# Low parts of 48 half weight tiles computed by GpSimdE instead of VectorE, between the last token block and the feed-forward part

## The chip, the cores and the metric

One Trainium2 chip, all 8 cores, each running the same program on its own data. The metric is the device time of the slowest core in microseconds (us). Every core computes the states over all 2048 tokens and the output for its own 256 tokens (`OWN`), so nothing is exchanged between cores.

## What is computed

One layer of a streaming encoder on x of 2048 x 1024 in float32. Cut to what matters:

```python
h = modulate(rmsnorm(x, norm_mix_w), shift_a, scale_a)
proj = h @ w_in                       # retention and gated-delta heads, 4 + 4
mixed = token_mix(proj, ...)          # chunkwise recurrences, head norms, silu gates
x = x + gate_a * (mixed @ w_out)
h = modulate(rmsnorm(x, norm_mlp_w), shift_m, scale_m)
x = x + gate_m * (square(relu(h @ w_ff1)) @ w_ff2)
return rmsnorm(x, norm_final_w)
```

## The kernel before

Every dense product is made in two parts per operand for accuracy: a value is split into a high part (rounded to the matmul's format) and a low part (the rest), and TensorE multiplies high by high, high by low and low by high (lines 559 to 561). A weight tile is 1024 x 128; it is loaded whole into one of three buffers `raw` and split in two halves of 128 x 512. ScalarE (ACT) makes the high part of a half (`hi`, L897), and the low part is `raw` minus that high part: on VectorE (`lo`, L1664) or on GpSimdE (POOL in the profile; `lo`, L1871). The halves lie in six slots of `w2`. High and low part of a half are made `LEAD` = 3 halves ahead of the half that TensorE works on, and each engine issues them at the same place of the program, in its `dense(d)`.

`TILES` lists the weight tiles in order: 64 for the four token blocks (`PROJ`, 16 windows of 4), 16 for the core's own tokens (`OWNP`), 8 for the output projection (`OUT`), and 64 for the feed-forward part (`FF1`, `FF2`), so a half has an index `local` from 0 to 303. Halves 32 to 127 are `fetched`: they were split for the first token block, saved to memory, and come back already split. Which engine makes a low part is told by the list `LO_DVE`, by half: GpSimdE for halves 0 to 31, VectorE for 128 to 303.

The walk goes through windows `w` of 24 slots `s`. In each slot every engine's program places its dense steps, and steps of the recurrences of three earlier units beside them: `unit_*` (n = w-1), `whole_*` (n = w-2), `chain_*` and `state_dve` (n = w-3). Windows 16 to 18 hold the `OWNP` tiles, the end of the recurrences, the own queries (`rotate_own`, `own_conv`, `retention_*`) and the first two `OUT` tiles. Then come `delta_products(1)`, two more `OUT` tiles, `delta_turn(1)`, and with `summed_dense` the last four `OUT` tiles, each of whose eight pieces VectorE adds to `x1` (L1684), ACT squares (L960) and TensorE sums (L817). Every engine executes its own queue in order. On GpSimdE the queue also holds the powers (`delta_power` L1917, `own_power` L1921, L1899, L1947, L1950), a mask (L1908), a copy (L1911) and `mixed_low` (L1885), which the output projection waits for.

Names used below: L1412, L1418, L1420, L1444 to L1450 are steps of a unit on VectorE (an 8 x 8 inversion and a rotation); L1507 to L1512 rotate the own keys and queries; L1476 makes `rz` and L1484 the state, both for TensorE's L712, L715 and L718; L1597 to L1625 are sums and scales of the delta heads; L1367 is a gate.

What sets who does a low part and who waits for it:

```python
LO_DVE = [local >= 8 * UNITS for local in range(2 * len(TILES))]

def lo_ready(local):
    mine = [LO_DVE[i] for i in range(local + 1) if not fetched(i)]
    return ("w_lo_dve", mine.count(True)) if LO_DVE[local] else ("w_lo", mine.count(False))
```

TensorE waits for `lo_ready(local)` at a half's first matmul, and the queue of SyncE waits for it before it loads the `raw` buffer anew (L446).

Of the kernel before, what the change touches and what calls it, by code (L numbers as in the profile page):

```python
# [30 lines left out]
UNITS = NB * HEADS  # L31
# [38 lines left out]
def dense_plan():  # L70

    tiles, windows = [], []
    for w in range(WALK):
        if w < UNITS:
            new = [(PROJ, w, i, 0) for i in (GK, GV, RK, RV)]
        else:
            new = [(OWNP, h, i, 0) for h, i in OWN_ORDER[OWN_AT[w - UNITS]:OWN_AT[w - UNITS + 1]]]
            if w == WALK - 1:
                new += [(OUT, 0, y, 0) for y in range(FFG - FILL)]
        count = KT * len(new)  # L80
        windows.append((KT * len(tiles), [(s + 1) * count // SLOTS - s * count // SLOTS for s in range(SLOTS)]))
        tiles += new
    tiles += [(OUT, 0, y, 0) for y in range(FFG - FILL, FFG)]
    tiles += [(OUT, 1, y, 0) for y in range(FFG)]
    one = [[(FF1, 0, g, i) for i in range(FFG)] for g in range(NG)]
    two = [[(FF2, 0, g, i) for i in range(FFG)] for g in range(NG)]
    tiles += one[0]
    for g in range(1, NG):
        tiles += one[g] + two[g - 1]
    tiles += two[NG - 1]  # L90
    return tiles, windows


TILES, WINDOWS = dense_plan()
TILE_AT = {t: g for g, t in enumerate(TILES)}
FIRST_FILL, DELTA_OUT, FIRST_FF = (TILE_AT[t] for t in ((OUT, 0, FFG - FILL, 0), (OUT, 1, 0, 0), (FF1, 0, 0, 0)))
# [48 lines left out]
def fetched(local):  # L145

    return local // 2 in FETCHED
# [14 lines left out]
    return ADA_MOVES[local % HALVES] + sum(i < 2 * SAVED or fetched(i) for i in range(local % HALVES, local + 1, HALVES))  # L162


LO_DVE = [local >= 8 * UNITS for local in range(2 * len(TILES))]


def lo_ready(local):

    mine = [LO_DVE[i] for i in range(local + 1) if not fetched(i)]  # L170
    return ("w_lo_dve", mine.count(True)) if LO_DVE[local] else ("w_lo", mine.count(False))

# [53 lines left out]
def build(nc, w_all, w_gate, ada_first, ada_late, c_row, mod_par, par, masks, quad, rmask, xT, xo, rope, rope_own, real, out):  # L226
    ctx = ExitStack()
    with ctx:
# [1023 lines left out]
        def _(e):  # L1252
# [407 lines left out]
            def lo(local):  # L1660

                tile = raw_index(local // 2)
                e.wait_ge(S["w_hi"], split_index(local) + 1)
                e.tensor_tensor(w2[:, 1, local % HALVES, :], raw[:, tile % NRAW, local % 2 * NT:(local % 2 + 1) * NT],  # L1664
                                w2[:, 0, local % HALVES, :].bitcast(F32), ALU.subtract).then_inc(S["w_lo_dve"], 1)

            def dense(d):
# [3 lines left out]
                ahead = 2 * g + k // 4 + LEAD  # L1671
                if k % 4 == 0 and ahead < 2 * len(TILES) and LO_DVE[ahead]:
                    lo(ahead)
# [192 lines left out]
        def _(e):  # L1866
            def lo(local):

                tile = raw_index(local // 2)
                e.wait_ge(S["w_hi"], split_index(local) + 1)  # L1870
                e.tensor_tensor(w2[:, 1, local % HALVES, :], raw[:, tile % NRAW, local % 2 * NT:(local % 2 + 1) * NT],  # L1871
                                w2[:, 0, local % HALVES, :].bitcast(F32), ALU.subtract).then_inc(S["w_lo"], 1)
# [15 lines left out]
            def dense(d):  # L1888
                g, k = divmod(d, KT)
                ahead = 2 * g + k // 4 + LEAD  # L1890
                if k % 4 == 0 and ahead < 2 * len(TILES) and not LO_DVE[ahead] and not fetched(ahead):
                    lo(ahead)
# [211 lines left out]
```

## Time and profile before

| | |
|---|---|
| median of 3 runs | 1010.23 us (1009.89 to 1017.43) |
| profiled execution | 1009.57 us |
| its span, slowest core | 1007.8 us |
| spans of the cores | 1005.0 to 1007.8 us |
| PE busy | 933.1 us, 93% |
| VectorE (DVE) busy | 689.3 us, 68% |
| ACT busy | 552.2 us, 55% |
| GpSimdE (POOL) busy | 112.6 us, 11% |
| DMA | 161.40 MB, mean 160 GB/s |

The span runs from the first to the last instruction of the slowest core. A share is an average over parts with different limits: TensorE is busy without a break in the feed-forward part and in the token blocks, and not in between, so what a change between them is worth is read from the stretch from 640 to 810 us alone.

### The profile page before, as it was taken

To read this page: it belongs to the slowest core of one execution; us is meant where nothing else is said; L and a number is where in the kernel's file an instruction comes from. 1 tells how busy PE (TensorE), PEld (TensorE's weight loads), DVE (VectorE), ACT (ScalarE), POOL (GpSimd) and SP (SyncE) were. 2 spreads that over 40 slices of the span, in tenths; PEclk is the share of its full clock that TensorE was granted. 3 is DMA by queue.
4 is the path that set the end of the run, shared out by engine and by line. 5 is a ranking of instruction groups with operands and counts; after the bars stand their busy time and mean duration, and the time that the engine had idled before them with its cause. 6 is when DMAs were issued, how large, how long until landed. Compare 5 with 4: busy or idle time off the path is not lost.

```text
span 1007.8 us, 17346 instructions; the slowest of 8 cores (1005.0 to 1007.8 us)
## 1 busy us (share of the span) xinstructions
PE 933.1 (93%) x6036; PEld 830.1 (82%) x6036; DVE 689.3 (68%) x1657; ACT 552.2 (55%) x1411; POOL 112.6 (11%) x98
## 2 busy tenths in 40 slices
PE   3798998999999999999999999989898799999996
PEld 2767777878888878788878888879797699999996
DVE  4855685866875776767577646568768577777774
ACT  2546667756456665644864554665344465555452
POOL 0343342000100000010000100110021000000000
PEclk9997999999999999999999999999999889999998
DMA  8996475756354446544444533112223345555552
GB/s 256 300 268 251 157 218 204 219 194 193 127 172 152 138 145 220 166 146 147 153 161 151 164 106 111 57 63 85 77 91 106 104 138 180 185 186 180 183 185 63
DMA packets 61255, 161.40 MB, mean 160 GB/s; under 512 B 5488, under 2 KB 6768, under 8 KB 60016
## 3 DMA queue, kind: packets, MB, share of 16 engines
q1 hardware_dynamic: 55840, 142.98, 44.7%
q10 hardware_dynamic: 5328, 17.30, 5.4%
q8 instruction: 49, 0.80, 0.3%
q14 instruction: 38, 0.31, 0.1%
HBM read 142.44 MB, written 17.83 MB: 159 GB/s over the span
## 4 chain that ended last, share of the span: by engine, by line
PE 50%; issue 25%; DVE 13%; ACT 9%; DMA 1%; POOL 0%; ACTq 0%; DVEq 0%; SPq 0%; POOLq 0%
PE acc L559 9%; PE acc L561 9%; PE acc L560 9%; PE pm L567 6%; PE pm L573 5%; ACT mixA L1022 2%; PE pm L578 2%; PE pm L715 1%; PE pm L712 1%; PE pm L718 1%; ACT mixB L1057 1%; DMA xb<-in_xT 1%; ACT hT L997 1%; PE pm L723 1%; ACT w L897 1%
## 5 line engine op out<-in xcount | busy, mean ns | idle before, releaser
L559 PE MATMUL acc<-hT,w 128*128 128x512 f32 (+2 forms) x960 | 357.3, 372 | 12.3 <-DVE hT L1855 4.7
L561 PE MATMUL acc<-hT,w 128*128 128x512 f32 (+2 forms) x960 | 331.3, 345 | 0.0
L560 PE MATMUL acc<-hT,w 128*128 128x512 f32 (+2 forms) x960 | 331.0, 345 | 0.0
L559 PEld LDWEIGHTS acc<-hT,w 128*128 128x128 f32 x960 | 185.8, 194 | 29.8 <-issue 6.4
L561 PEld LDWEIGHTS acc<-hT,w 128*128 128x128 f32 x960 | 184.5, 192 | 22.9
L560 PEld LDWEIGHTS acc<-hT,w 128*128 128x128 f32 x960 | 186.0, 194 | 13.8 <-issue 0.7
L897 ACT ACTIVATE w<-raw 128x512 fp32r<-128x512 f32 x208 | 126.5, 623 | 30.1 <-DMA raw<-in_w_all 27.8
L1664 DVE TENSOR_TENSOR w<-raw,w 128x512 fp32r<-128x512 f32 x176 | 121.0, 692 | 26.0 <-ACT w L897 25.6
L573 PEld LDWEIGHTS pm<-compact,mixA 128*128 128x128 f32 x512 | 65.5, 191 | 10.7 <-DVE compact L1432 3.9
L1360 DVE SCALAR_TENSOR_TENSOR yc<-pg,para,yc 128x512 f32<-128x512 f32 x96 | 73.6, 767 | 0.4
L559 PE MATMUL acc<-hid,w 128*128 128x256 f32 x256 | 72.9, 285 | 0.1
L560 PE MATMUL acc<-hid,w 128*128 128x256 f32 x256 | 72.4, 283 | 0.0
L561 PE MATMUL acc<-hid,w 128*128 128x256 f32 x256 | 72.4, 283 | 0.0
L1484 DVE SCALAR_TENSOR_TENSOR states<-states,eg,pm 128x128 f32<-128x128 f32 x52 | 18.0, 346 | 76.3 <-PE pm L718 76.1
L573 PE MATMUL pm<-compact,mixA 128*128 128x32 f32 x512 | 64.1, 269 | 2.3 <-DVE compact L1429 2.3
L1101 ACT ACTIVATE rz<-pm,small 128x128 f32<-128x128 f32 x56 | 21.0, 375 | 65.4 <-PE pm L715 65.0
L567 PE MATMUL pm<-mixA,X 128*128 128x128 f32 x384 | 52.7, 281 | 0.3 <-ACT X L1093 0.3
L1871 POOL TENSOR_TENSOR w<-raw,w 128x512 fp32r<-128x512 f32 x32 | 43.5, 1366 | 78.4 <-ACT w L897 78.4
L567 PEld LDWEIGHTS pm<-mixA,X 128*128 128x128 f32 x384 | 49.6, 194 | 2.8 <-ACT X L1093 0.5
L1899 POOL TENSOR_TENSOR small<-small 128x4 f32<-128x4 f32 x16 | 16.1, 1007 | 303.6 <-DVE small L1382 303.6
L1012 ACT ACTIVATE gsums<-consts,gparts 128x128 fp32r<-128x128 f32 x128 | 39.1, 391 | 19.3 <-DVE gparts L1348 19.3
L559 PEld LDWEIGHTS acc<-hid,w 128*128 128x128 f32 x256 | 49.1, 192 | 0.4 <-issue 0.2
(260 smaller groups left out, 1596.2 us busy)
## 6 DMA issues: line engine op xcount, KB each, us to landing
raw<-in_w_all SPq DMA_DIRECT2D x104, 512.0 KB, 3.4
w<-w_split SPq DMA_DIRECT2D x96, 512.0 KB, 4.1
w_split<-w SPq DMA_DIRECT2D x32, 512.0 KB, 5.9
late<-in_ada_late ACTq DMA_DIRECT2D x30, 512.0 KB, 4.5
xb<-in_xT SPq DMA_DIRECT2D x8, 1024.0 KB, 9.1
mixA<-in_ada_first SPq DMA_DIRECT2D x12, 512.0 KB, 7.3
mixB<-in_ada_first SPq DMA_DIRECT2D x4, 512.0 KB, 12.3
late<-in_ada_late SPq DMA_DIRECT2D x2, 512.0 KB, 8.1
```

Source lines behind the costliest of these rows:

```text
L559: e.matmul(bank, whi, x[:, 0, :], start=first, stop=False)
L560: e.matmul(bank, whi, x[:, 1, :], start=False, stop=False)
L561: m = e.matmul(bank, wlo, x[:, 0, :], start=False, stop=last)
L567: m = e.matmul(sub(bank, t), sub(lhs, t), sub(rhs, t), start=True, stop=True)
L573: m = e.matmul(qsub(bank, t), sub(lhs, t), rhs[:, t, :], start=True, stop=True)
L578: m = e.transpose(sub(bank, t), sub(x, t), ident)
L897: e.activation(w2[:, 0, local % HALVES, :], raw[:, tile % NRAW, local % 2 * NT:(local % 2 + 1) * NT], ACT.Copy).then_inc(S["w_hi"], 1)
L1012: ins = e.activation(sub(part, t), upper, ACT.Copy, scale=g)
L1101: e.activation(z_of(n, t), fTR, ACT.Copy, scale=bnk(n)[:, t:t + 1]).then_inc(S["z_ready"], 1)
L1360: ins = e.scalar_tensor_tensor(out=y, in0=pg[:, i, j:j + NT], scalar=cw[:, j:j + 1], in1=y, op0=ALU.mult, op1=ALU.add)
L1664: e.tensor_tensor(w2[:, 1, local % HALVES, :], raw[:, tile % NRAW, local % 2 * NT:(local % 2 + 1) * NT], w2[:, 0, local % HALVES, :].bitca ...
L1871: e.tensor_tensor(w2[:, 1, local % HALVES, :], raw[:, tile % NRAW, local % 2 * NT:(local % 2 + 1) * NT], w2[:, 0, local % HALVES, :].bitca ...
```

## The change

```diff
-LO_DVE = [local >= 8 * UNITS for local in range(2 * len(TILES))]
+LO_DVE = [local >= 2 * FIRST_FF for local in range(2 * len(TILES))]
```

`8 * UNITS` is 128. `FIRST_FF` is the index of the first feed-forward tile, 64 + 16 + 8 = 88, so the new bound is 176. The low parts of halves 128 to 175, which are 48 in number (`OWNP` and `OUT`), go from VectorE's queue to GpSimdE's, each at the same place of the program. The low parts of the feed-forward part stay on VectorE. TensorE's and ACT's instructions are the same as before; the semaphores that TensorE and SyncE wait on follow `lo_ready`.

VectorE's queue in window 16, at the inversion of the last unit and the rotation of the own keys (`rkown`), before:

```order
L1412 TENSOR_TENSOR mixA<-pm,mixB 128x512
L1664 TENSOR_TENSOR w<-raw,w 128x512
L1476 SCALAR_TENSOR_TENSOR rz<-pm,negc,vnat 128x128
L1444 SCALAR_TENSOR_TENSOR mixB<-pm,ropes 128x4x64
L1446 TENSOR_TENSOR mixB<-pm,ropes 128x4x64
L1447 TENSOR_TENSOR mixB<-pm,ropes 128x512
L1450 TENSOR_TENSOR mixB<-mixB 128x512
L1664 TENSOR_TENSOR w<-raw,w 128x512
L1507 TENSOR_TENSOR rsw<-rsw,ropeT 128x1024
L1418 TENSOR_TENSOR fold<-pm,fold 128x4x7
L1420 TENSOR_TENSOR fold<-fold 128x4x7
```

The same place with the change:

```order
L1412 TENSOR_TENSOR mixA<-pm,mixB 128x512
L1476 SCALAR_TENSOR_TENSOR rz<-pm,negc,vnat 128x128
L1444 SCALAR_TENSOR_TENSOR mixB<-pm,ropes 128x4x64
L1446 TENSOR_TENSOR mixB<-pm,ropes 128x4x64
L1447 TENSOR_TENSOR mixB<-pm,ropes 128x512
L1450 TENSOR_TENSOR mixB<-mixB 128x512
L1507 TENSOR_TENSOR rsw<-rsw,ropeT 128x1024
L1418 TENSOR_TENSOR fold<-pm,fold 128x4x7
L1420 TENSOR_TENSOR fold<-fold 128x4x7
```

The two low parts are gone and the rest keeps its order; `pm` lies in PSUM, the other names in SBUF.

GpSimdE's queue from window 16 to the feed-forward part, as one piece of the difference (rows with + are new):

```order
 L1908 TENSOR_TENSOR mixA<-mixA,consts 128x512
 L1911 COPY ykown<-yk 128x256
+L1871 TENSOR_TENSOR w<-raw,w 128x512 x15
 L1950 TENSOR_TENSOR small<-small 128x8
+L1871 TENSOR_TENSOR w<-raw,w 128x512 x4
 L1947 TENSOR_TENSOR small<-small 128x8
+L1871 TENSOR_TENSOR w<-raw,w 128x512 x5
 L1885 TENSOR_TENSOR hT<-mixB,hT 128x256 x4
+L1871 TENSOR_TENSOR w<-raw,w 128x512 x2
 L1917 TENSOR_TENSOR small<-small 128x2x3
+L1871 TENSOR_TENSOR w<-raw,w 128x512 x6
 L1885 TENSOR_TENSOR hT<-mixB,hT 128x256 x3
 L1917 TENSOR_TENSOR small<-small 128x2
+L1871 TENSOR_TENSOR w<-raw,w 128x512 x4
 L1885 TENSOR_TENSOR hT<-mixB,hT 128x256
+L1871 TENSOR_TENSOR w<-raw,w 128x512 x5
```

Between `L1908` and the first power 15 low parts now stand, and four stand between the second `L1917` (`delta_power(1)`) and the last `L1885` (`mixed_low(7)`).

VectorE's queue in the last four `OUT` tiles, before (the eviction L1684 and the low part take turns to the end) and then with the change:

```order
L1585 SCALAR_TENSOR_TENSOR mixB<-pm,para,xb 128x256
L1664 TENSOR_TENSOR w<-raw,w 128x512
L1684 SCALAR_TENSOR_TENSOR xb<-acc,small,xb 128x256
L1664 TENSOR_TENSOR w<-raw,w 128x512
L1684 SCALAR_TENSOR_TENSOR xb<-acc,small,xb 128x256
L1664 TENSOR_TENSOR w<-raw,w 128x512
L1684 SCALAR_TENSOR_TENSOR xb<-acc,small,xb 128x256
```

```order
L1585 SCALAR_TENSOR_TENSOR mixB<-pm,para,xb 128x256
L1684 SCALAR_TENSOR_TENSOR xb<-acc,small,xb 128x256 x5
L1664 TENSOR_TENSOR w<-raw,w 128x512
L1684 SCALAR_TENSOR_TENSOR xb<-acc,small,xb 128x256
L1664 TENSOR_TENSOR w<-raw,w 128x512
L1684 SCALAR_TENSOR_TENSOR xb<-acc,small,xb 128x256
L1664 TENSOR_TENSOR w<-raw,w 128x512
L1684 SCALAR_TENSOR_TENSOR xb<-acc,small,xb 128x256
```

Five of the eight evictions now follow one another, and the three low parts that are left are those of the first feed-forward halves, made three halves ahead.

## Rows read from the trace of the kernel before

**Rows 1.** Busy time by stretch: length, PE, PEld, DVE, ACT, POOL (x), clock, DMA, GB/s
```profile
686.10:689.70 3.60, 3.50 (x17) 3.51 (x17) 3.39 (x13) 0.00 (x0) 0.00 (x0) 0.53 0.00 0
...
830.00:980.00 150.00, 149.96 (x1250) 149.79 (x1249) 110.39 (x210) 79.76 (x158) 0.00 (x0) 1.00 0.59 183
```

**Rows 2.** Timeline, TensorE: start, us, instruction, [idle before <-releaser]
```profile
686.20 0.74 PE L712 MATMUL pm<-late,yk 128*128 128x128 f32 x2 [1.95 <-DVE late L1484]
...
707.50 0.49 PE L715 MATMUL pm<-rz,U 128*128 128x128 f32 x2 [1.79 <-DVE rz L1476]
...
731.94 2.05 PE L723 MATMUL pm<-th,ykown 128*128 128x128 f32 x16 [0.53 <-DVE th L1367]
...
750.91 1.58 PE L723 MATMUL pm<-late,th 128*128 128x128 f32 x12 [1.14 <-DVE states L1484]
...
759.76 0.49 PE L718 MATMUL pm<-rz,knat 128*128 128x128 f32 x2 [1.94 <-ACT rz L1101]
...
764.30 0.87 PE L735 MATMUL pm<-consts,mixA 128*128 128x128 f32 x6 [1.14 <-DVE mixA L1625]
...
779.38 0.28 PE L559 MATMUL acc<-hT,w 128*128 128x256 f32 x1
...
783.26 0.39 PE L559 MATMUL acc<-hT,w 128*128 128x256 f32 x1 [0.99 <-POOL hT L1885]
```

**Rows 3.** Busy time by stretch, of line L1664 (low parts on VectorE) alone
```profile
674.50:686.10 11.60, 2.05 (x3) 1.00 0.27 92
699.40:707.10 7.70, 1.33 (x2) 1.00 0.31 91
721.70:731.90 10.20, 2.65 (x4) 1.00 0.32 103
```

**Rows 4.** Timeline, VectorE: one low part and the step behind it
```profile
678.00 0.68 DVE L1664 TENSOR_TENSOR w<-raw,w 128x512 fp32r<-128x512 f32 x1
678.60 0.35 DVE L1476 SCALAR_TENSOR_TENSOR rz<-pm,negc,vnat 128x128 f32<-128x128 f32 x1
```

**Rows 5.** The page's costliest groups (mean ns), and line L1871's durations
```profile
L1664 DVE TENSOR_TENSOR w<-raw,w 128x512 fp32r<-128x512 f32 x176 | 121.0, 692 | 26.0 <-ACT w L897 25.6
...
L1871 POOL TENSOR_TENSOR w<-raw,w 128x512 fp32r<-128x512 f32 x32 | 43.5, 1366 | 78.4 <-ACT w L897 78.4
...
L1871 POOL TENSOR_TENSOR w<-raw,w x32: 1267/1290/2248, 28.3 to 179.8; 128x512 fp32r<-128x512 f32 x32
```

**Rows 6.** Timelines of GpSimdE and VectorE where a low part of GpSimdE overlaps
```profile
133.86 1.82 POOL L1871 TENSOR_TENSOR w<-raw,w 128x512 fp32r<-128x512 f32 x1
...
134.66 1.06 DVE L1420 TENSOR_TENSOR fold<-fold 128x28 f32<-128x28 f32 x1
...
135.97 0.18 DVE L1420 TENSOR_TENSOR fold<-fold 128x24 f32<-128x24 f32 x1
```

**Rows 7.** Timeline, ACT: first and last of four high parts, 677 to 684 us
```profile
677.02 0.65 ACT L897 ACTIVATE w<-raw 128x512 fp32r<-128x512 f32 x1
...
683.12 0.62 ACT L897 ACTIVATE w<-raw 128x512 fp32r<-128x512 f32 x1
```

**Rows 8.** Timeline, GpSimdE: the two powers of the delta heads and `mixed_low(7)`
```profile
761.73 1.32 POOL L1917 TENSOR_TENSOR small<-small 128x6 f32<-128x6 f32 x1 [8.60 <-DVE small L1615]
...
776.82 1.07 POOL L1917 TENSOR_TENSOR small<-small 128x2 f32<-128x2 f32 x1 [1.28 <-DVE small L1615]
782.48 0.73 POOL L1885 TENSOR_TENSOR hT<-mixB,hT 128x256 fp32r<-128x256 f32 x1 [4.59 <-ACT hT L1112]
```

**Rows 9.** Timelines of TensorE and VectorE in the last `OUT` tiles
```profile
790.35 0.51 PE L817 MATMUL pm<-consts,mixB 128*128 128x2 f32 x4
...
791.73 0.69 DVE L1664 TENSOR_TENSOR w<-raw,w 128x512 fp32r<-128x512 f32 x1 [1.00 <-ACT w L897]
792.34 0.48 DVE L1684 SCALAR_TENSOR_TENSOR xb<-acc,small,xb 128x256 f32<-128x256 f32 x1
...
798.62 0.47 DVE L1684 SCALAR_TENSOR_TENSOR xb<-acc,small,xb 128x256 f32<-128x256 f32 x1
```

## The prediction

> **What bounds the kernel now.** I read the stretches first. From 830 to 980 us, the feed-forward part, TensorE is busy 149.96 of 150 us [rows 1]; nothing that the change touches can shorten that. The 48 half tiles that change hands lie before it, from 650 to 792 us. There TensorE does stop, and its timeline says for what: for the state update L1484 (1.95 us before 686.20), for `rz` L1476 (1.79 before 707.50), for `th` L1367 (0.53), for L1484 again (1.14), for ACT (1.94), for L1625 (1.14), and for GpSimdE's `hT` (0.99 before 783.26) [rows 2]. Five of these seven end on VectorE, whose queue holds the low parts L1664 among its own steps: 3, 2 and 4 of them in three stretches that end in a stall [rows 3]. So the low parts are partly on the path that sets the end.
>
> **What is removed.** 48 instructions L1664 leave VectorE. One holds its queue for 0.60 us: the one at 678.00 is followed by `rz` at 678.60 [rows 4]. All together 29 us, but only those ahead of a stall count: 3 x 0.6 = 1.8 us ahead of 686.20, 2 x 0.6 = 1.2 us ahead of 707.50.
>
> **What is added.** The same 48 on GpSimdE, 1.29 us each by the median of the 32 that GpSimdE makes now (mean 1.36, against 0.69 on VectorE [rows 5]); 48 x 1.29 = 62 us in a stretch of 142 us, so GpSimdE is less than half full. The price lies elsewhere. At 133.86 a GpSimdE low part starts while VectorE runs; it lasts 1.82 instead of 1.29 us, and VectorE's L1420, whose inputs both lie in SBUF, takes 1.06 us at 134.66 and 0.18 at 135.97 [rows 6]. That is 0.88 us of waiting until GpSimdE ends (133.86 + 1.82 = 135.68). So one low part on GpSimdE costs VectorE between nothing (its next steps read PSUM) and 1.29 us (it arrives just behind). I take 1.1, between 0.88 and 1.29, where VectorE's queue is full and the steps have two SBUF inputs.
>
> The Trainium skill says the same on its page SBUF — State Buffer, section "Who interferes with whom": a VectorE instruction with two SBUF inputs and a GpSimdE instruction that reads SBUF exclude each other for the whole instruction, while one with a single SBUF input does not take part. By that rule alone each low part costs up to its full length, and by a view of independent engines it costs nothing; rows 6 side with the rule.
>
> **The sum, stretch by stretch.**
> - A, 674.5 to 686.1. VectorE is full. Removed 1.8 us. Added: the high parts that end from 677.7 to 683.7 are four [rows 7], and GpSimdE does theirs only after L1908, which waits for L1412 and is ahead of them in its queue (the order shown above). The steps L1418 and L1420 alternate there, L1418 reads PSUM and lets GpSimdE in, L1420 then waits. 4 x 1.1 = 4.4. Net +2.6 (bounds: -1.8 with no waiting; 4 x 1.29 - 1.8 = +3.4).
> - B, 699.4 to 707.1. Removed 1.2, two low parts of GpSimdE added at 1.1. Net +1.0 (-1.2 to +1.4).
> - C, ahead of 731.94. Four low parts leave [rows 3], but TensorE's stall for L1367 is 0.53: -0.5 (0 to -0.5; L1573 and L1567 in between are reductions of one input).
> - D, ahead of 750.91. Two low parts are on the path of the stall of 1.14, between a tanh, L1367, L1585 (PSUM) and L1484; GpSimdE is hardly in its way: -1.1 (0 to -1.1).
> - E, 755 to 764.3. The low part ahead of L1597 goes (-1.0 at the stall of 1.94). But right behind `delta_power(0)` on GpSimdE (761.73, 1.32 us [rows 8]) two low parts are ready, and L1621 and L1625, which need its result, have SBUF inputs: +1.29 for the first. Net +0.2 (-1.6 to +1.6; the upper end has a second low part in front of L1625).
> - F, 776 to 783.3. `delta_power(1)` ends at 776.82 + 1.07 = 777.89. Now four low parts stand between it and `mixed_low(7)`: 777.89 + 4 x 1.29 + 0.73 = 783.78, where the row has 782.48 + 0.73 = 783.21 [rows 8]. TensorE waits for that at 783.26 [rows 2]: +0.6, and I add 0.3 for L1625 being held in between: +0.9 (0 to +1.6).
> - G, the second half of the output projection. VectorE's evictions L1684 come every 2.09 us ((798.62 - 792.34) / 3), because each stands behind a low part, that behind a high part on ACT, and that behind the square of the eviction before. TensorE had ended the fifth of its eight pieces by 790.35, and VectorE took it up at 792.34: 1.94 us late [rows 9]. Without low parts in front that lateness goes. For the last three pieces the low parts stay on VectorE (they belong to the feed-forward part), so the pace of 2.09 stays from there: 790.4 + 3 x 2.09 = 796.7 for the last eviction instead of 798.62. -1.9 (bounds: 0, if GpSimdE is late with F; -1.9).
> - TensorE's clock. After the stall at 686.20 the granted clock is 0.53 for 3.6 us [rows 1], near 1.2 GHz, which costs 3.6 x 0.47 = 1.7 us. With a stall of about 4.6 us in A it lasts somewhat longer, and the stall at 707.50, after which nothing was lost, grows to about 2.8 us. I put +0.8 on both together (bounds: -1.7, when the stall in A goes; +2.3 with a second such stretch and a longer first).
>
> Sum: 2.6 + 1.0 - 0.5 - 1.1 + 0.2 + 0.9 - 1.9 + 0.8 = +2.0 us. Against the profiled execution, 1009.57 us (span 1007.8), that gives 1011.6. The median of the runs, 1010.23, is 0.7 above that execution, so by the median it would be 1012.2; I keep 1011.6. This is a change of 0.2%, which a measurement of this kernel can hardly tell from none: about 1% either way is what it tells.
>
> **The rivals.**
> 1. Faster, 0.34. The mechanism is the relief of VectorE's queue with little waiting for SBUF. For it: most steps of VectorE in D and G read PSUM, and ACT's high parts, not VectorE, release many of the low parts. Against it: rows 6. It decides in A and B: below 0.6 us per low part there, VectorE gains. With a wait of 0.3 us, A is 4 x 0.3 - 1.8 = -0.6 and B -0.6, without the clock's term and with F at 0.6: -0.6 - 0.6 - 0.5 - 1.1 + 0.2 + 0.6 - 1.9 = -3.9, time 1005.7. With every bound at its low end (-1.8 - 1.2 - 0.5 - 1.1 - 1.6 + 0 - 1.9 - 1.7 = -9.8) 999.8.
> 2. Slower by more than the sum, 0.13. Every low part blocks in full (A +3.4, B +1.4, E +1.6, F +1.6) and the clock falls in two places (+2.3), with C and D at 0 and G at -1.9: +8.4, time 1018.0. For it: the pair of rows 6, at a wait of 0.88 us for one low part. Against: GpSimdE gets in only when VectorE leaves a gap, and VectorE is idle between the stretches. The rule named above from the Trainium skill's page SBUF — State Buffer speaks for this rival.
> 3. TensorE waits for the low parts themselves, because GpSimdE takes twice as long: 0.03. The tightest place is the first piece behind `delta_power(1)`: its low part ends at 777.89 + 1.29 = 779.2 and TensorE takes it at 779.38 [rows 2]; elsewhere a low part is made three half tiles ahead. If it is late by one more low part there, +1.3, time 1012.9. That the lead is lost everywhere would need GpSimdE to be full, which 62 of 142 us excludes.
>
> **How the numbers follow.** My forecast (net between -1 and +5 us) has 0.5, the rivals 0.34, 0.13 and 0.03. The range runs from 1004.5 (most of rival 1) to 1017.0 (most of rival 2). Faster by over 1%, below 999.5 on the profiled execution, needs all low bounds at once: 0.03. Slower by over 1%, above 1019.7, needs more than all the high ones: 0.03. Within 1%: 0.94.
>
> **What would show it.** In the changed kernel's profile: L1664 x128 and L1871 x80; L1420 and L1507 between 678 and 690 us with single executions of 1 us and more; the stall before L712 in A longer than 1.95 us (forecast 4.6), with a stretch of half clock behind it; the stall before L715 in B near 2.8 us; the stalls of D gone; `mixed_low(7)` released by low parts of GpSimdE; evictions L1684 at TensorE's own pace of about 1.9 us, then three at 2.09; the feed-forward part as long as before. What would make the prediction wrong: L1420 and L1507 undisturbed in A, so that its stall shrinks instead, or a TensorE that waits for L1871.

## The result and the profile after

| | before | after |
|---|---|---|
| median of 20 runs each | 1011.43 us | 1013.88 us (1012.27 to 1029.05) |
| ratio after to before | | 1.0039, 95% interval 1.0025 to 1.0054 |
| median span of one undisturbed core | 1007.1 us | 1009.0 us |
| PE busy | 933.1 us | 949.3 us |
| VectorE busy | 689.3 us | 674.4 us |
| GpSimdE busy | 112.6 us | 178.0 us |

The change costs 3.9 us, 0.4% (2.5 to 5.5 by the interval). The span row takes the cores whose granted clock over the whole execution was above 0.965: 146 of after, and 222 of before from the later comparison of experiments 1, 2, 3 and 7, since no spans of before stand with this result. One core becomes 1.9 us slower (before's median is 1006.65 to 1007.1 in the three later comparisons, so up to 2.4). The metric is the slowest of eight. Where all eight cores are above 0.965, the slowest lies 2.4 us above the median core in after and 1.2 to 2.1 in before, which explains part of the step from 1.9 to 3.9; the rest stays open.

The profiled execution of after took 1022.18 us, because its cores 0 and 1 ran for 160 us at a clock of 0.79 (PE's 949.3 us are of core 0 and hold that stretch; on core 7 they are 931.5); such a stretch falls on some cores in many executions of every kernel here, so the stretches below are read on cores 7 and 2, and core medians leave such cores out.

The page of after: busy times, then two of the costliest groups (busy, mean ns | idle before, releaser).

```profile
PE 949.3 (93%) x6036; PEld 847.6 (83%) x6036; DVE 674.4 (66%) x1609; ACT 550.9 (54%) x1411; POOL 178.0 (17%) x146
...
L1871 POOL TENSOR_TENSOR w<-raw,w 128x512 fp32r<-128x512 f32 x80 | 110.9, 1396 | 148.8 <-ACT w L897 148.8
L1664 DVE TENSOR_TENSOR w<-raw,w 128x512 fp32r<-128x512 f32 x128 | 87.4, 687 | 7.7 <-ACT w L897 7.3
```

The change did what it says: L1664 x128, L1871 x80. 121.0 [rows 5] - 87.4 = 33.6 us of low parts left VectorE, yet its busy time fell by only 14.9. The other 18.7 us are VectorE steps that grew longer. GpSimdE gained 65.4 us.

Core 7 by stretch (length, PE, PEld, DVE, ACT, POOL busy (x), clock, DMA share, GB/s):

```profile
745.00:785.00 40.00, 34.40 (x285) 33.41 (x283) 22.67 (x45) 18.25 (x39) 31.05 (x28) 1.00 0.35 110
...
835.00:980.00 145.00, 145.00 (x1211) 145.00 (x1210) 106.93 (x203) 74.88 (x150) 0.00 (x0) 1.00 0.64 184
```

The feed-forward part is as full as before [rows 1]. GpSimdE is busy 31 of 40 us at 745 to 785, and no stall of TensorE on core 7 from 640 to 812 us ends on L1871.

The stalls of TensorE on core 7, to be held against [rows 2]:

```profile
678.73 0.49 PE L715 MATMUL pm<-rz,U 128*128 128x128 f32 x2 [0.37 <-DVE rz L1476]
...
688.31 0.80 PE L712 MATMUL pm<-late,yk 128*128 128x128 f32 x2 [4.34 <-DVE late L1484]
...
711.62 0.49 PE L715 MATMUL pm<-rz,U 128*128 128x128 f32 x2 [3.08 <-DVE rz L1476]
...
734.27 0.49 PE L715 MATMUL pm<-rz,U 128*128 128x128 f32 x2 [1.01 <-DVE rz L1476]
...
760.91 0.49 PE L718 MATMUL pm<-rz,knat 128*128 128x128 f32 x2 [0.87 <-ACT rz L1101]
...
766.91 0.87 PE L735 MATMUL pm<-consts,mixA 128*128 128x128 f32 x6 [3.16 <-DVE mixA L1625]
...
785.11 0.39 PE L559 MATMUL acc<-hT,w 128*128 128x256 f32 x1 [1.31 <-POOL hT L1885]
...
807.26 0.55 PE L559 MATMUL acc<-hT,w 128*128 128x256 f32 x1 [4.67 <-DVE hT L1855]
```

Three stalls grew: before L712 from 1.95 to 4.34, before L715 from 1.79 to 3.08, before L735 from 1.14 to 3.16. Others shrank or went: the 1.14 before 750.91 is gone, 1.94 became 0.87.

What stands behind the first, VectorE and then GpSimdE of core 7:

```profile
680.58 2.30 DVE L1507 TENSOR_TENSOR rsw<-rsw,ropeT 128x1024 f32<-128x1024 f32 x1
...
683.01 1.06 DVE L1420 TENSOR_TENSOR fold<-fold 128x28 f32<-128x28 f32 x1
...
684.32 0.97 DVE L1420 TENSOR_TENSOR fold<-fold 128x24 f32<-128x24 f32 x1
...
686.54 1.03 DVE L1420 TENSOR_TENSOR fold<-fold 128x20 f32<-128x20 f32 x1
...
687.82 0.17 DVE L1420 TENSOR_TENSOR fold<-fold 128x16 f32<-128x16 f32 x1
```

```profile
680.07 7.47 POOL L1871 TENSOR_TENSOR w<-raw,w 128x512 fp32r<-128x512 f32 x4
```

While GpSimdE runs its four low parts (680.07 to 687.54), four VectorE steps with two inputs in SBUF take 0.8 to 1.1 us longer, as many as there are low parts. Not every such step does: the second rotation, L1509 at 685.21, takes its usual 1.21 on this core (on cores 4 and 6, whose stall is 4.62, it takes 2.34). The first L1420 behind them takes 0.17 again. The four low parts last 7.47 us, not 4 x 1.29 = 5.16: GpSimdE waits too.

The second stall, GpSimdE and then VectorE:

```profile
706.50 2.20 POOL L1871 TENSOR_TENSOR w<-raw,w 128x512 fp32r<-128x512 f32 x1 [1.29 <-ACT w L897]
...
709.59 2.84 POOL L1871 TENSOR_TENSOR w<-raw,w 128x512 fp32r<-128x512 f32 x2 [0.89 <-ACT w L897]
```

```profile
704.54 1.76 DVE L1509 TENSOR_TENSOR pr<-pr,ropeT 128x1024 f32<-128x1024 f32 x1
...
707.48 1.38 DVE L1520 TENSOR_SCALAR yc<-pg,para 128x256 f32<-128x256 f32 x1
708.89 2.42 DVE L1523 SCALAR_TENSOR_TENSOR yc<-pg,para,yc 128x256 f32<-128x256 f32 x3
711.23 0.34 DVE L1476 SCALAR_TENSOR_TENSOR rz<-pm,negc,vnat 128x128 f32<-128x128 f32 x1
```

Undisturbed, on the same core, the three take 1.21, 0.35 and 1.53 us. They grew by 0.55, 1.03 and 0.89, together 2.47. Two low parts left (1.2). Net +1.27, and the stall grew by 1.29.

The third, before L735:

```profile
762.27 1.32 POOL L1917 TENSOR_TENSOR small<-small 128x6 f32<-128x6 f32 x1 [0.31 <-DVE small L1615]
763.56 2.48 POOL L1871 TENSOR_TENSOR w<-raw,w 128x512 fp32r<-128x512 f32 x2
```

```profile
763.62 1.22 DVE L1621 SCALAR_TENSOR_TENSOR small<-small 128x6 f32<-128x6 f32 x1 [1.18 <-POOL small L1917]
764.88 1.98 DVE L1625 TENSOR_TENSOR mixA<-mixA,small 128x768 f32<-128x768 f32 x1
```

L1621 is what waits for the power L1917. GpSimdE's next instruction, a low part, starts when the power ends, 0.06 us ahead of L1621, and L1621 takes 1.22 instead of 0.17. The second low part does the same to L1625: 1.98 instead of 0.96.

GpSimdE ahead of `mixed_low(7)`, to be held against [rows 8], and VectorE's evictions, against [rows 9]:

```profile
778.49 0.70 POOL L1917 TENSOR_TENSOR small<-small 128x2 f32<-128x2 f32 x1 [0.65 <-DVE small L1615]
779.16 5.21 POOL L1871 TENSOR_TENSOR w<-raw,w 128x512 fp32r<-128x512 f32 x4
784.33 0.72 POOL L1885 TENSOR_TENSOR hT<-mixB,hT 128x256 fp32r<-128x256 f32 x1
```

```profile
790.58 0.48 DVE L1684 SCALAR_TENSOR_TENSOR xb<-acc,small,xb 128x256 f32<-128x256 f32 x1 [1.40 <-PE acc L561]
792.46 0.48 DVE L1684 SCALAR_TENSOR_TENSOR xb<-acc,small,xb 128x256 f32<-128x256 f32 x1 [1.40 <-PE acc L561]
794.56 0.48 DVE L1684 SCALAR_TENSOR_TENSOR xb<-acc,small,xb 128x256 f32<-128x256 f32 x1
```

The evictions now wait for TensorE, 1.44 and then 1.88 us apart, up to the first one behind a low part, and come every 2.10 from there.

Last, TensorE's clock in the same execution: TensorE of core 2 by stretch (length, PE busy (x), clock, DMA share, GB/s), then where its way through the changed part begins and ends, the same two rows of core 7 of before, and core 0 of before by stretch.

```profile
684.00:688.00 4.00, 2.63 (x12) 0.57 0.28 109
688.00:692.00 4.00, 4.00 (x23) 0.58 0.00 0
...
708.00:712.00 4.00, 2.86 (x11) 0.55 0.48 160
712.00:716.00 4.00, 4.00 (x18) 0.59 0.16 62
...
768.00:772.00 4.00, 4.00 (x21) 0.50 0.00 1
```

```profile
675.79 0.49 PE L715 MATMUL pm<-rz,U 128*128 128x128 f32 x2 [0.37 <-DVE rz L1476]
...
810.89 0.55 PE L559 MATMUL acc<-hT,w 128*128 128x256 f32 x1 [4.68 <-DVE hT L1855]
```

```profile
679.09 0.49 PE L715 MATMUL pm<-rz,U 128*128 128x128 f32 x2 [0.97 <-DVE rz L1476]
...
808.10 0.55 PE L559 MATMUL acc<-hT,w 128*128 128x256 f32 x1 [4.67 <-DVE hT L1855]
```

```profile
705.00:709.00 4.00, 4.00 (x15) 0.57 0.48 166
```

From the L715 ahead of A to the start of the feed-forward part, core 7 needs 808.10 - 679.09 = 129.0 us before and 807.26 - 678.73 = 128.5 after. Core 2 of after, with the same stalls (4.33, 3.08 and 3.15 on cores 2, 3 and 5), needs 810.89 - 675.79 = 135.1. The 6.6 us between the two cores come from stretches at the lower clock, 1.2 GHz: core 7 has one behind the stall at 688 (3.4 us lost), core 2 has three, behind each of the three grown stalls. Lost time is here (1 - clock) x length. Cores 3 and 5 are like core 2 (135.1, 135.2), cores 4 and 6 between (130.8, 130.6). The cores of before lie between 128.5 and 130.3.

Before too, the same stalls have different ends. On all eight cores of before TensorE waits 1.79 us ahead of L715; on cores 0, 2, 4 and 6 it then loses 1.7 us to the lower clock (the last row, core 0), on the other four nothing. From 640 to 830 us the cores of before lose 6.8 to 11.9 us, 9.8 on average, and cores 2 to 7 of after 8.5 to 15.4, 12.5 on average: 2.7 more.

### The profile page after: what moved, and what is told of

It reads as the page before. It is cut to its first block and busy times, and to the rows that moved or that the text cites. A ratio compares the mean times of both kernels' runs of the same rounds, so it can differ in the third digit from the quotient of the medians.

```text
span 1020.1 us, 17346 instructions; the slowest of 8 cores (1007.1 to 1020.1 us)
## 1 busy us (share of the span) xinstructions
PE 949.3 (93%) x6036; PEld 847.6 (83%) x6036; DVE 674.4 (66%) x1609; ACT 550.9 (54%) x1411; POOL 178.0 (17%) x146
## 5 line engine op out<-in xcount | busy, mean ns | idle before, releaser
L559 PE MATMUL acc<-hT,w 128*128 128x512 f32 (+2 forms) x960 | 363.3, 378 | 10.7 <-DVE hT L1855 4.7
L561 PE MATMUL acc<-hT,w 128*128 128x512 f32 (+2 forms) x960 | 337.1, 351 | 0.0
L560 PE MATMUL acc<-hT,w 128*128 128x512 f32 (+2 forms) x960 | 336.9, 351 | 0.0
L559 PEld LDWEIGHTS acc<-hT,w 128*128 128x128 f32 x960 | 192.9, 201 | 28.0 <-issue 6.1
L561 PEld LDWEIGHTS acc<-hT,w 128*128 128x128 f32 x960 | 191.8, 200 | 23.0
L560 PEld LDWEIGHTS acc<-hT,w 128*128 128x128 f32 x960 | 193.1, 201 | 13.9 <-issue 0.7
L1871 POOL TENSOR_TENSOR w<-raw,w 128x512 fp32r<-128x512 f32 x80 | 110.9, 1396 | 148.8 <-ACT w L897 148.8
L1664 DVE TENSOR_TENSOR w<-raw,w 128x512 fp32r<-128x512 f32 x128 | 87.4, 687 | 7.7 <-ACT w L897 7.3
L1360 DVE SCALAR_TENSOR_TENSOR yc<-pg,para,yc 128x512 f32<-128x512 f32 x96 | 75.9, 790 | 0.4
L559 PE MATMUL acc<-hid,w 128*128 128x256 f32 x256 | 73.8, 288 | 0.1
L560 PE MATMUL acc<-hid,w 128*128 128x256 f32 x256 | 73.4, 287 | 0.0
L561 PE MATMUL acc<-hid,w 128*128 128x256 f32 x256 | 73.4, 287 | 0.0
L559 PEld LDWEIGHTS acc<-hid,w 128*128 128x128 f32 x256 | 50.4, 197 | 0.2
L560 PEld LDWEIGHTS acc<-hid,w 128*128 128x128 f32 x256 | 50.4, 197 | 0.0
```

Of the source, the lines that this page charges most:

```text
L559: e.matmul(bank, whi, x[:, 0, :], start=first, stop=False)
L560: e.matmul(bank, whi, x[:, 1, :], start=False, stop=False)
L561: m = e.matmul(bank, wlo, x[:, 0, :], start=False, stop=last)
L1360: ins = e.scalar_tensor_tensor(out=y, in0=pg[:, i, j:j + NT], scalar=cw[:, j:j + 1], in1=y, op0=ALU.mult, op1=ALU.add)
```

## The experiments

Theory: GpSimdE's low parts stop VectorE in A, B, E and F, the low parts taken out of C, D and G bring time, and what the larger stalls do to the clock is added. Rival: the time comes or goes elsewhere (GpSimdE being late itself, clock alone), and moving fewer low parts changes it in proportion. All kernels are the kernel before with the list written as below, and differ in the set alone where nothing else is said. Their lines are one further down, and those of GpSimdE three or four in experiments 4 and 5. "Core median" is the median span of undisturbed cores as in the table above, with that of before from the same comparison.

```diff
-LO_DVE = [local >= 8 * UNITS for local in range(2 * len(TILES))]
+ON_POOL = ...
+LO_DVE = [local >= 8 * UNITS and local not in ON_POOL for local in range(2 * len(TILES))]
```

**1. G alone.**

```diff
+ON_POOL = set(range(171, 176))
```

> Only the low parts of halves 171 to 175 (the last OUT tiles) go to GpSimdE, the other 43 stay on VectorE. Theory 1 (a low part on GpSimdE helps where VectorE's own steps read PSUM, here the evictions L1684): the evictions follow TensorE at about 1.9 us, the last three at 2.09, the stretch shrinks by 1.9 us, ratio 0.998, and no VectorE step gets longer. Rival (GpSimdE's 1.29 us per low part is too slow behind the high part): TensorE waits for L1871, ratio 1.000 or above. The stalls before L712 (1.95) and L715 (1.79) stay as before under both.

Measured: ratio 0.9958 (0.9921 to 0.9995), core median 1004.65 against 1007.1: -2.4 us. The stalls at A and B are 1.96 and 1.79 us, as before. Term G is real, and free of GpSimdE's price, since the evictions read PSUM and VectorE has room there.

**2. A alone.**

```diff
+ON_POOL = set(range(134, 139))
```

> Only halves 134 to 138 go to GpSimdE, whose low parts fall into stretch A. Theory 1 (two SBUF inputs on VectorE exclude a low part on GpSimdE): L1507 and three L1420 take 1.0 to 2.3 us, the stall before L712 is 4.4 to 4.6 us instead of 1.95, and the granted clock is at half for about 7 us instead of 3.4, so +2.5 for the stall and +1.7 for the clock, in all up to +4.3 us, ratio 1.002 to 1.004. Rival (the loss of the change comes from all places alike): a ninth to a tenth of the measured 3.9 us, under 0.5 us, ratio 1.000.

Measured: core median 1009.7 against 1007.1: +2.6 us; ratio 1.0009 (0.9969 to 1.0049), too wide to say it alone. Core 5, TensorE and then VectorE and GpSimdE:

```profile
685.48 0.80 PE L713 MATMUL pm<-late,yk 128*128 128x128 f32 x2 [4.61 <-DVE late L1485]
```

```profile
677.48 2.29 DVE L1508 TENSOR_TENSOR rsw<-rsw,ropeT 128x1024 f32<-128x1024 f32 x1
...
679.90 1.07 DVE L1421 TENSOR_TENSOR fold<-fold 128x28 f32<-128x28 f32 x1
...
682.10 2.34 DVE L1510 TENSOR_TENSOR rkown<-rkown,ropeT 128x1024 f32<-128x1024 f32 x1
```

The two rotations (1.08 and 1.12 longer) and two L1421 (0.89 and 0.78) make +3.87. Less the three low parts that left (1.8) this is +2.07. The stall of 0.97 ahead of it shrinks by 0.60, that of 1.95 grows by 2.66: +2.06.

**3. Does reading do it?** GpSimdE writes zeros in the same place, in the same order, and reads nothing; the low parts of these five halves are left out of the computation.

```diff
+                if local in ON_POOL:
+                    e.memset(w2[:, 1, local % HALVES, :].bitcast(F32), 0.0).then_inc(S["w_lo"], 1)
+                    return
```

> As e2_a_only, but for halves 134 to 138 GpSimdE writes zeros over the low part (a memset of the same 128 x 512, at the same place, with the same semaphores) instead of computing it: the low parts of these five halves are left out of the result. It reads nothing from SBUF. Theory 1: L1420 and L1507 are undisturbed (0.18 and 1.22 us), the stall before L712 shrinks from 1.95 to about 0.1 us (three low parts of 0.6 leave VectorE), the half clock behind it goes, ratio 0.998. Rival (the stall comes from the order of GpSimdE's queue or from its writes): L1420 still waits 0.9 us, stall 4.4 us as in e2_a_only.

Measured: the stall is 0.75 us (not the 0.1 expected), L1421 takes 0.18 to 0.19 and L1508 1.21, and no lower clock follows. Core median 1003.2 against 1007.1: -3.9 us. But each memset lasts only 0.53 us, so length was not excluded. Hence the same over bytes, which takes GpSimdE 1.76 to 1.80 us a piece, longer than a low part:

```diff
-                    e.memset(w2[:, 1, local % HALVES, :].bitcast(F32), 0.0).then_inc(S["w_lo"], 1)
+                    e.memset(w2[:, 1, local % HALVES, :].bitcast(mybir.dt.uint8), 0).then_inc(S["w_lo"], 1)
```

> As e4_a_no_read, but the memset that stands for the low part on GpSimdE goes over the same bytes one by one (uint8), so that it lasts about as long as a low part or longer (0.53 us in e4_a_no_read, where it was not a fair match for 1.29 us). The low parts of halves 134 to 138 are left out. Theory 1 (only what GpSimdE reads excludes VectorE's steps with two SBUF inputs): L1420 stays at 0.17 to 0.19 us and L1507 at 1.2 while a memset of over 1 us runs, the stall before L712 is 0.7 us as in e4_a_no_read. Rival (any long GpSimdE instruction on SBUF, by its length): L1420 or L1507 take about 1 us more, and the stall before L712 is well above 0.75 us, towards 4.6.

Core 5, GpSimdE, VectorE and TensorE:

```profile
679.21 7.04 POOL L1873 MEMSET w<- 128x2048 uint8 x4
```

```profile
679.75 1.21 DVE L1508 TENSOR_TENSOR rsw<-rsw,ropeT 128x1024 f32<-128x1024 f32 x1
...
681.09 0.19 DVE L1421 TENSOR_TENSOR fold<-fold 128x28 f32<-128x28 f32 x1
```

```profile
683.88 0.49 PE L713 MATMUL pm<-late,yk 128*128 128x128 f32 x2 [0.75 <-DVE late L1485]
```

GpSimdE is busy throughout and VectorE is not slowed at all. This kernel has one execution, 1006.1 us; its eight cores have a median of 1003.0. It is GpSimdE's reading of SBUF that stops VectorE, not its being busy, its writing or its order. The Trainium skill, page SBUF — State Buffer, section "Who interferes with whom", says this of a VectorE instruction with two SBUF inputs: it contends with a GpSimdE instruction that reads SBUF and not with one that only writes it. The trace agrees, 0.19 against 1.07 us for the same L1421.

**4. The change without A.**

```diff
+ON_POOL = set(range(128, 176)) - set(range(134, 139))
```

> The changed kernel with one part undone: the low parts of halves 134 to 138 are back on VectorE. Theory 1: the stall before L712 is 1.95 us again, half clock behind it 3.4 us and not 7: 2.6 us less than the changed kernel for an undisturbed core, so -0.7 us against the kernel before, ratio 0.999; the stalls before L715 (3.1) and L735 (3.1) stay. Rival (the parts aren't additive, the delay of A is taken up by later slack): as the changed kernel, 1.002 to 1.004.

Measured: 1011.04 us, ratio 0.9985 (0.9956 to 1.0014), core median 1007.0 against 1006.8. So by the medians A is worth about 1.7 us of the change's 1.9 on a core, and the rest nets to about nothing. The cores are spread wide here (999.2 to 1010.1), and by the means, 1005.9 against 1006.8, A is worth 2.8 and the rest gains 0.9; the expectation had 2.6 and 0.7. Core 1 has 1.95 before L713 again, but 3.08 before L716 and 3.16 before L736, as in after. In the profiled execution core 0, with the same three stalls, had one stretch of the lower clock behind A (10.9 us lost from 640 us to the end, span 1000.0), and core 1 two more, at 705 and at 763 us (18.6 lost, span 1006.9).

**5. B alone.**

```diff
+ON_POOL = {142, 143, 144}
```

> Only the three low parts of stretch B (halves 142 to 144) on GpSimdE. Theory: VectorE's conv steps of the own queries wait for them, the stall before L715 at about 707 us grows from 1.8 to about 3.1 us, and cores lose 0 to 1.7 us more to half clock behind it: +1.3 to +3 us per core. Rival (B cost its time only because A was late in front of it): the stall stays at 1.8 us and the time does not change.

Measured: core median 1008.35 against 1006.65: +1.7 us; the ratio, 0.9964 (0.99 to 1.0027), can't tell it. Core 4, TensorE:

```profile
682.16 0.49 PE L713 MATMUL pm<-late,yk 128*128 128x128 f32 x2 [1.95 <-DVE late L1485]
...
704.74 0.80 PE L716 MATMUL pm<-rz,U 128*128 128x128 f32 x2 [3.07 <-DVE rz L1477]
```

1.28 us more with A untouched, so B stands by itself. Behind it cores 3, 4 and 7 lose 3.4 us to the lower clock, core 0 loses 1.7, the other four nothing.

**6. E and F alone**, the low parts behind the two powers.

```diff
+ON_POOL = {161, 162} | set(range(167, 171))
```

> Only halves 161, 162 and 167 to 170 go to GpSimdE, those that stand right behind the two powers in its queue. Theory 1: GpSimdE starts the next low part in the instant in which it ends the power, and L1621 and L1625, which wait for the power, have two SBUF inputs: L1621 1.2 us and L1625 2.0 us instead of 0.17 and 0.96, the stall before L735 about 3 us instead of 1.14, hT 0.3 us later: +2.0 to +2.5 us, and on cores where the clock falls once more +1.7; ratio 1.002 to 1.004. Rival (these delays are slack, since TensorE has other stalls right behind): within 0.5 us, 1.000.

Measured: ratio 1.0043 (1.0008 to 1.0077), core median 1010.3 against 1006.8: +3.5 us. Core 2 stalls 3.21 us before L736 (before: 1.14) and 1.77 before `hT` (0.99), and has a stretch of the lower clock behind each. Six low parts of 48 cost as much by the ratio as the whole change, and more on one core (+3.5 against +1.9).

**7. The gains without the prices.**

```diff
+ON_POOL = set(range(128, 176)) - (set(range(134, 139)) | set(range(142, 145)) | {149, 161, 162} | set(range(167, 171)))
```

> As the changed kernel, but the low parts of halves 134 to 138 (A), 142 to 144 (B), 149 (C), 161, 162 and 167 to 170 (behind the two powers) stay on VectorE; 33 go to GpSimdE. Theory 1: the losses of A, B and of the powers go, the gains ahead of 731.94, 750.91, 759.76 and in the last OUT tiles stay: -0.5 - 1.1 - 1.0 - 1.9 = -4.5 us, ratio 0.9955 (0.994 to 0.998), and a clock not worse than before. Rival (any low part on GpSimdE costs VectorE about what it takes from it): ratio 1.000. Rival 2 (the clock decides): the sum of half-clock time is as in the changed kernel, ratio 1.002.

Measured: core median 999.7 against 1007.1: -7.4 us. From the L716 ahead of A to the feed-forward part core 2 needs 799.39 - 677.64 = 121.75 us, and the others 121.7 to 122.3. Before it was 129.0.

```profile
684.84 0.49 PE L713 MATMUL pm<-late,yk 128*128 128x128 f32 x2 [1.95 <-DVE late L1485]
...
755.29 0.49 PE L719 MATMUL pm<-rz,knat 128*128 128x128 f32 x2 [0.88 <-ACT rz L1102]
...
759.22 0.87 PE L736 MATMUL pm<-consts,mixA 128*128 128x128 f32 x6 [1.07 <-DVE mixA L1626]
```

The ratio, of the slowest core, is 0.9958 (0.9913 to 1.0004), which does not quite tell it from none; its lowest run is 1001.86 us, where before's lowest is 1009.37.

**8. The best found.** Experiment 7 and the three low parts of the first feed-forward halves, which pace the last evictions. It was measured twice.

```diff
+ON_POOL = set(range(128, 179)) - (set(range(134, 139)) | set(range(142, 145)) | {149, 161, 162} | set(range(167, 171)))
```

> As e3_chosen, and the low parts of halves 176 to 178 (the first of the feed-forward part, made during the last OUT tiles) go to GpSimdE too, 36 in all. Theory 1: none of the last eight evictions stands behind a low part; the last three come at TensorE's 1.9 us instead of 2.09, and the square sum after them 0.6 to 0.8 us earlier than in e3_chosen: 8.0 us less than the kernel before for an undisturbed core (e3_chosen: 7.4), ratio 0.992. Rival (the last pieces were held by ACT's high parts and squares, not by VectorE): as e3_chosen.

> The same kernel as e8_best once more, in more rounds (36 of the 48 low parts on GpSimdE; VectorE keeps those of halves 134 to 138, 142 to 144, 149, 161, 162 and 167 to 170, and gives up 176 to 178). Theory (the gains of C, D and G are real and the disturbed cores of the last comparison hid them): median 1002 to 1005 us, 6 to 8 us below the kernel before of the same comparison. Rival (part of the gain came from the cores on which it was measured): less than 3 us below.

Measured: core medians 998.9 against 1006.8 and 998.9 against 1006.65, -7.9 and -7.75 us; lowest runs 1001.98 and 1001.2, against 1009.15 and 1008.57. The slowest-core ratios, 0.9969 (0.9925 to 1.0013) and 0.9979 (0.991 to 1.0047) do not settle it, and the second median, 1016.4 us, misses the 1002 to 1005 expected. For the metric of the slowest core the gain is seen only where all eight cores have a mean clock above 0.965: medians of 1003.73 (4 executions) against 1010.38 (18), and 1002.88 (2) against 1009.66 (11); in experiment 7 1002.96 (4) against 1011.01 (16). In these three comparisons 94 of the 296 cores of the faster kernels are below that clock, against 116 of 696 of before; whether the faster kernels bring this on themselves is open. On the single core above it the gain is shown. The evictions keep 1.88 us to the last (core 2: 778.49 to 790.77 in seven steps, of which the first two are 1.44), and the way to the feed-forward part is 799.29 - 678.16 = 121.1 us, 0.6 less than in 7.

## Why the prediction was right or wrong

1011.6 us was forecast and 1013.88 measured. The ratio gives +3.9 us where the sum gave +2.0, and one core's +1.9 agrees with the sum in total, but not term by term: that agreement is partly luck, since terms that were too high and a clock term that was too low offset each other. Two of the sum's own figures are slightly off: E's parts, -1.0 and +1.29, make +0.3 and not +0.2, and 792.34 - 790.35 in G is 1.99, not 1.94.

- **A, forecast +2.6, stall 4.6: right in mechanism.** Stall 4.34 to 4.62; net +1.8 on core 7 and +2.1 in experiment 2, as the stall ahead of it lost 0.6. Experiment 3 shows the cause. The low parts stopped the long rotations as well as L1420, both of them in experiment 2 and one of them on core 7.
- **B, +1.0, stall 2.8: right,** 3.08 and +1.3, with three waits of 0.5 to 1.0 us instead of two of 1.1.
- **C, -0.5:** about -0.3. The stalls of 0.29, 0.52 and 0.53 became one of 1.01: one low part meets L1523 in this stretch (2.43 instead of 1.53).
- **D, -1.1: right,** the stall is gone.
- **E, +0.2: mis-sized.** I counted one block of 1.29, and "a second low part in front of L1625" as the upper end. Both came: L1621 +1.05 and L1625 +1.02, the stall before L735 +2.02, and experiment 6 shows it with these two low parts alone. Less the 1.07 and 0.28 saved at 759.8 and 762 us it is +0.7.
- **F, +0.9: too high on core 7.** The chain was as worked out: 779.16 + 5.21 = 784.37, + 0.72 = 785.05 (two starts overlap by 0.04), and TensorE takes `hT` at 785.11. But TensorE came to that point with less lead lost: 0.77 us of small stalls between (0.29, 0.09 and 0.39) went with VectorE's low parts, which the sum left out. From L735 to `hT` it is 18.20 us, before 18.95, so -0.8 in place of +0.9. These stalls account for 0.45 of it (0.77 less the 0.32 by which the stall before `hT` grew).
- **G, -1.9: right.** From `hT` to L872 it is 16.78 us on core 7, before 18.91: -2.1.
- **The clock, +0.8: the step that failed.** It was put at bounds of -1.7 to +2.3, and as one number for all cores, read from core 1 alone, where nothing is lost behind the stall at 707.50. On four of the eight cores of before 1.7 us are lost there. Without it the terms as measured make 1.8 + 1.3 - 0.3 - 1.1 + 0.7 - 0.8 - 2.1 = -0.5 us, where the forecast had +1.2. Core 7 shows this sign: it loses 8.5 us to the clock from 640 to 830 us in both kernels, as one longer stretch behind A was set off by a shorter one at 799 to 813, and its way, the 0.6 saved ahead of it included, shrinks by 1.1, 0.6 more than the terms. The other five undisturbed cores pay 2.1 to 6.6 us more for the same way. So the slowdown that was measured on a core is for the most part clock, 2.7 us on average against the forecast's 0.8: behind the stalls near 705 to 712 and 759 to 767 us a core of before loses nothing or 1.7 us each time, and a core of after nothing, 1.7 or 3.4.

Rival 2 was near in this: a second place where the clock falls. It failed in its other half, since not every low part blocked in full. Its bound of +2.3 was too low too: there are three places, not two. Rival 1 was wrong about A, B and E and right about what lies outside them: without the prices the same relief gives -7.4, where C, D and G sum to -3.5, with the -1.0 in E -4.5. Of the 2.9 more, 0.8 are the small stalls named at F, and most of the rest is clock: from 640 us to the end 10.6 to 12.7 us are lost in experiment 7 and 12 to 17 before. Four cores of before lose 6.8 us behind the last evictions, where experiment 7 loses 5.1; the other four lose 1.7 behind the stalls at 705 and at 759 us, where experiment 7 loses nothing. Rival 3 did not occur.

## What to carry to other kernels

Moving work from VectorE to GpSimdE is priced by who reads SBUF at the same moment, not by the busy share: go through the VectorE steps with two SBUF inputs that stand ahead of a stall, and leave the work on VectorE there. Where VectorE waits for a small GpSimdE result, GpSimdE's next queued instruction starts first and stops the very step that waited, so put nothing that reads SBUF right behind such a result. Price a grown stall with what the clock does behind it, and for a metric of the slowest core take the worst core's case, not the mean.

## What was not expected of the hardware

- VectorE's L1520, a TENSOR_SCALAR whose only SBUF tensor is `pg` (its multiplier comes from `para`, in SBUF too), was stopped as well: 1.38 us at 707.48 against 0.35, ending 0.16 us behind GpSimdE's low part (706.50 + 2.20 = 708.70). So one SBUF tensor input is not enough to be safe. The Trainium skill's page SBUF — State Buffer, section "Who interferes with whom", exempts a single SBUF input only outside VectorE's 2-port modes, a condition that the prediction left out; whether L1520 ran in such a mode no run here shows.
- The exclusion holds both ways: that low part took 2.20 instead of 1.29, as L1512 ran until 707.55.
- After the same stall in the same program, some cores lose 1.7 or 3.4 us to the lower clock and others none: behind the stall of 3.07 us in experiment 5 four of eight do. What selects them stays open; it was not tried.
- Lost clock is not all lost time. Experiment 2's core 5 loses 3.4 us behind A instead of 1.7, and from L713 to L716 it needs 22.29 us instead of 21.29: 1.0 of the 1.7. That VectorE bounds part of that stretch is the likely reason; it was not tried.
- GpSimdE's memset of 128 x 512 fp32 took 0.53 us, the same bytes as uint8 1.76 to 1.80.
